# Issuing the sample-cache shift copies from ScalarE at the top of a layer

**Trace summary.** The page is one execution under the profiler, slowest core; times in us unless marked ns, Lnnn a source line. Parts: engine busy times, 40 slices in busy tenths (PEclk is TensorE's granted clock), DMA queues, the critical chain, the costliest instruction groups (busy, mean ns, idle before and its releaser), DMA issues.

```text
span 2184.3 us, 16427 instructions
## 1 busy us (share of the span) xinstructions
PE 1758.4 (80%) x5070; PEld 906.6 (42%) x5070; DVE 1145.6 (52%) x2784; ACT 531.4 (24%) x1717; POOL 831.6 (38%) x773
## 2 busy tenths in 40 slices
PE   7986987887776888778789688978778777787877
PEld 4545765333332333233245476753333333333333
DVE  1335034577776775444405431446777777644443
ACT  2123021322322222222220231122232222322222
POOL 2232002545443554544214210115544445454451
PEclk9995898989998998989989869989989999998898
DMA  4778537999999999999829693469999999999996
GB/s 144 252 230 296 171 96 267 390 421 420 420 421 420 395 421 421 420 421 421 359 86 304 191 336 111 167 240 420 420 420 420 421 413 421 421 421 421 421 421 255
DMA packets 142813, 739.06 MB, mean 338 GB/s; under 512 B 15662, under 2 KB 59139, under 8 KB 68229
## 3 DMA queue, kind: packets, MB, share of 16 engines
q0 software_dynamic: 94464, 639.20, 71.8%
q1 hardware_dynamic: 48260, 98.82, 13.8%
HBM read 733.07 MB, written 47.94 MB: 358 GB/s over the span
## 4 chain that ended last, share of the span: by engine, by line
PE 45%; DMA 38%; DVE 6%; ACT 6%; issue 2%; POOL 2%; ACTq 1%; DVEq 1%; SPq 0%; POOLq 0%
DMA arena<-peer_uv,idx 26%; PE bank L1040 19%; PE bank L1071 9%; DMA xt<-peer_uv,idx 8%; PE bank L1202 5%; PE bank L1187 4%; PE bank L1159 2%; DVE arena L836 2%; DMA wring<-peer_wq 2%; DMA wring<-w_in 1%; POOL arena L474 1%; ACT weight L520 1%; ACT diag L525 1%; DVE xt L836 1%; PE bank L1011 1%
## 5 line engine op out<-in xcount | busy, mean ns | idle before, releaser
L1040 PE MATMUL bank<-arena,diag 128*128 128x512 f32 x1536 | 737.9, 637 | 176.4 <-ACT diag L525 176.0
L474 POOL DMA_INDIRECT arena<-peer_uv,idx x384 | 473.2, 1232 | 731.1 <-PE bank L1040 404.8
L836 DVE SCALAR_TENSOR_TENSOR arena<-arena,xn 128x1024 f32<-128x1024 f32 x384 | 464.6, 1225 | 337.3 <-DMA arena<-peer_uv,idx 334.8
L1040 PEld LDWEIGHTS bank<-arena,diag 128*128 128x128 f32 x1536 | 305.2, 203 | 607.5 <-issue 361.6
L517 ACT ACTIVATE act<-hid 128x4 f32<-128x4 f32 x144 | 29.5, 205 | 957.1 <-DVE arena L836 663.0
L1071 PE MATMUL bank<-wring,xt 128*128 128x344 f32 (+1 forms) x768 | 227.4, 455 | 3.4 <-DMA wring<-w_in 3.4
L1040 PE MATMUL bank<-yt,diag 128*128 128x512 f32 x192 | 129.6, 812 | 117.7 <-ACT diag L525 117.5
L525 ACT ACTIVATE diag<-ident,weight 128x128 f32<-128x128 f32 x576 | 184.1, 390 | 10.4 <-PE bank L1040 0.3
L1040 PE MATMUL bank<-wring,diag 128*128 128x512 f32 x384 | 185.2, 627 | 0.0
L836 DVE SCALAR_TENSOR_TENSOR wring<-wring,xn 128x1024 f32<-128x1024 f32 x96 | 116.5, 1224 | 124.8 <-DMA wring<-peer_uv,idx 124.8
L474 POOL DMA_INDIRECT wring<-peer_uv,idx x96 | 123.8, 1290 | 133.2 <-ACT qf L652 72.9
(11 more groups left out here) (245 smaller groups left out, 1421.3 us busy)
## 6 DMA issues: line engine op xcount, KB each, us to landing
kvs<-cache_a_kv_w SPq DMA_DIRECT2D x16, 2044.0 KB, 32.2
wring<-w_in SPq DMA_DIRECT2D x16, 1376.0 KB, 8.7
wring<-peer_wq SPq DMA_DIRECT2D x16, 1024.0 KB, 5.4
arena<-cache_a_kv_w POOLq DMA_DIRECT2D x40, 256.0 KB, 6.1
wring<-w_out SPq DMA_DIRECT2D x8, 1024.0 KB, 5.4
kvs<-cache_a_kv_w SPq DMA_DIRECT2D x16, 508.0 KB, 27.3
qf<-qrows POOLq DMA_DIRECT2D x8, 768.0 KB, 7.1
scores<-qrows POOLq DMA_DIRECT2D x8, 768.0 KB, 7.9
```

The lines of the kernel that those rows point to most:

```text
L474: pool.indirect_dma_start(out=ring[j], out_offset=None, in_=io["peer_uv"], in_offset=bass.IndirectOffsetOnAxis(ap=idx[:, n:n + 1], axis=0) ...
L836: last = v.scalar_tensor_tensor(out=ring[j][:, 0:D], in0=ring[j][:, 0:D], scalar=1.0, in1=xn[:, i, :], op0=ALU.mult, op1=ALU.mult, accum_o ...
L1040: last = pe.matmul(bank[b0 + half][:, :], diags[:, n % 16, :], ring[n % SLOTS][:, D + 512 * half:D + 512 * half + 512], start=False, stop= ...
```

**Timings so far.**

| | before |
|---|---|
| median of 3 runs (lowest, highest) | 2198.57 us (2193.68, 2199.62) |
| the profiled execution, time / span | 2186.08 us / 2184.3 us |
| granted TensorE clock, mean | 0.904 |
| TensorE busy | 1758.4 us (80%) |
| VectorE busy | 1145.6 us (52%) |
| GpSimd busy | 831.6 us (38%) |
| ScalarE busy | 531.4 us (24%) |
| DMA | 739.06 MB, mean 338 GB/s |

**Reference program.**

```python
def _dilated_gather_sample(q, kv_new, kv_buf, bias_tab, window, dil):
    lb = kv_buf.shape[1]
    kv_all = jnp.concatenate([kv_buf, kv_new], axis=1)
    ...
    return o, lse, kv_all[:, -lb:]          # the shifted cache is an output

def _layer_sample(x, kv_bufs, conv_buf, rel_bias, lp):
    q, k, v, zb, gb, u, vc = _mixer_front(_rms(x, g_mix), w_in, q_g, k_g, cv_g)
    ...                                      # attention, convolution, gated MLP
    h = x + _merge_out(ya, yb, yc, w_out)
    y = h + _peer(_rms(h, g_ffn), pq, pk1, pk2, pu, pv)
```

**Modification.** The loop that issues the copies is taken out of SyncE's program and put into ScalarE's, behind the norm that opens a layer. It waits for nothing there but ScalarE's own order. The copies and the semaphore that they raise are the same.

```diff
@@ SyncE
                 sp.wait_ge(proj_done, 24 * l + 30)
                 stream(0, 1, W_OUT, w_out, h_done, 12 * l + 9, 3)
 
-                sp.wait_ge(qkv_done, l + 1)
-                for b in range(0, NB):
-                    for (win, _), src, dst in zip(GROUPS, ("cache_a_kv_w128", "cache_a_kv_w512", "cache_a_kv_w2048"),
-                                                  ("kvs128", "kvs512", "kvs2048")):
-                        s_ = io[src].rearrange("l b r k h d -> l b (r k h d)")[l, b, NT * 256:win * 256]
-                        d_ = io[dst].rearrange("l b r k h d -> l b (r k h d)")[l, b, 0:(win - NT) * 256]
-                        sp.dma_start(d_.rearrange("(q n) -> q n", q=16), s_.rearrange("(q n) -> q n", q=16)).then_inc(shift_out, 16)
                 stream(1, N_OUT // 2, W_OUT, w_out, h_done, 12 * l + 9, 3)
@@ ScalarE
             for l in range(0, DEPTH):
                 a.wait_ge(x_done, 3 * l + 3)
                 norm(l, 0)
+
+                for b in range(0, NB):
+                    for (win, _), src, dst in zip(GROUPS, ("cache_a_kv_w128", "cache_a_kv_w512", "cache_a_kv_w2048"),
+                                                  ("kvs128", "kvs512", "kvs2048")):
+                        s_ = io[src].rearrange("l b r k h d -> l b (r k h d)")[l, b, NT * 256:win * 256]
+                        d_ = io[dst].rearrange("l b r k h d -> l b (r k h d)")[l, b, 0:(win - NT) * 256]
+                        a.dma_start(d_.rearrange("(q n) -> q n", q=16), s_.rearrange("(q n) -> q n", q=16)).then_inc(shift_out, 16)
 
                 a.wait_ge(prep_ps, l + 1)
```

**Effect.** Change in run time: +4.5%.

The kernel became slower. With the copies at the top of the layer it takes 2293.53 us (median of 4 runs, 2286.82 to 2300.72); the kernel before took 2196.12 us beside it (4 runs, 2187.52 to 2199.62). The ratio is 1.045, with a 95% interval of 1.0402 to 1.0498: 97.4 us more. The profiled execution took 2296.88 us, with a span of 2295.1 us; before, the span was 2184.3 us.

A forecast was written before the change was run, and what follows sets the result against it. The prediction took TensorE in the input projection as the bound. Late weight loads (9 us) with issuing (1 us) made 10 us a layer, 20 in all: 2198.6 + 20 = 2218 us, range 2195 to 2268.

The forecast's parts named there:

- Where the kernel is bound: Top of a layer, input projection: TensorE sets the pace, 14.2 us a chunk; weight loads hide only within about 14 us.
- Nothing comes back at the old place: Attention and output projection, where copies ran from 172 us: what moving them frees is off the path, so no gain.
- ScalarE's issuing nearly hides: Layer top: ScalarE issues for about 16 us behind 28 us of TensorE work in free banks, costing 1 us.
- Three weight loads a layer, each 3 us late: Input projection beside the copies: weight loads take 17.1 us like small writes, adding 9 us a layer.
- The way to no slowdown: Input projection: engines serve weight loads promptly among long copies, each under 14 us; time stays about 2197 us; no separate chance.
- the way far up: Input projection: weight loads queue behind the copies, costing 25 us a layer or more; no separate chance given.

**Why the prediction was wrong.**

**Where the kernel is bound: right.** The prediction put the limit at the input projection, where TensorE needs 14.2 us a chunk and a weight load must land in that time. It did become the place of nearly the whole loss.

**Nothing comes back at the old place: right.** With the copies left out altogether the kernel took 2193.97 us, against 2193.1 us with them.

**ScalarE's issuing nearly hides: right.** It held ScalarE for 16 us; the next weight load was issued at 55.37 us in place of 53.35, 2 us later where 1 us was forecast. With SyncE issuing the same copies at the same moment the kernel was no faster, 2313.79 us.

**Three weight loads a layer, each 3 us late: wrong, and this step broke the forecast of 2218 us.** The load of the third chunk alone was 50 us late, in each layer: it landed in 61.9 us, where the loads before had a median of 8.9 us. The main cause of the slowdown is this wait: TensorE stood idle for weights for 3.4 us in both layers together before, and for 101.3 us after, and the kernel became 97.4 us slower. The direction and the place came from the right mechanism; the term for late weights was far too small, and with it the sum (20 us forecast).

The mistake was to carry a landing time from one transfer to another without looking at their packets. I had taken the 17.1 us of 128 KB writes of new keys and values, made beside the copies, as what a load of 1376 KB would need. That was the median of writes that landed in 2.8 to 30.9 us. In the trace such a write is 32 packets of 4 KB, two for each of the 16 DMA engines, and one more for the completion; a weight load is 64 and one. The trace of the kernel before held a better row, the packets of the copies (q1) and of GpSimd's small writes (q0) from 172 to 190 us (packets, MB, share of the engines' time):

```profile
q1 hardware_dynamic: 210, 5.49, 88.9%
q0 software_dynamic: 210, 0.30, 4.8%
```

The two queues were served one for one, a turn in 18 us x 16 / 210 = 1.37 us. For the 64 packets of a weight load this gives an estimate of 88 us, more than the roughly 70 us for which the copies ran (172 to about 241 us). So the load could be expected to land only about when the copies end, and it did: in the changed kernel 568 of its 1024 packets had been served by 105 us, when the copies were nearly through, and it landed at 117.3 us.

Behind it is how the engines share: between 75 and 95 us they served 252 packets of the copies, 251 of the weight load and 250 of GpSimd's tiny writes, in turn, while the bytes stood at 6.46 against 0.35 MB. A copy made of runs up to 65 KB so takes almost all of the bandwidth from a load made of runs of 1.4 KB. The test of it: with the weights loaded in runs of 11.0 KB, as many bytes at the same moment beside the same copies, the load landed in 20.7 us with over 10 MB of the copies still to pass, and the change cost 43.5 us (2233.45 us with the copies at the top of the layer, 2189.98 us with them at their old place) and not 97.4.

**The way to no slowdown that I gave, that the engines serve the loads promptly among long copies, is refuted**; the way far up, loads that queue behind the copies for 25 us a layer or more, was the right one, and was given too little weight.

Two things stay open. With the long weight packets turns make 12 of the load's 20.7 us; its first packets came only about 5 us after the issue, and no run isolates why. And the copies themselves were not tested in short packets: two attempts to cut them (3384.31 and 2334.9 us) held ScalarE in its issuing, so they say nothing on this.

**What to carry to other kernels.**

Before a bulk copy is moved into a stretch that streams weights, count packets, not bytes: beside it a load lands after about its packets on one engine, times the time of one turn of the queues, or soon after the bulk copy ends, if that comes first. Copies that nobody waits for belong where the chain holds no transfer; here that was the attention and the output projection, where leaving them out gained nothing that could be measured. A stream that must run beside bulk copies should be laid out in long contiguous runs.

**What the runs showed of the hardware.**

- Where queues compete, packets are shared out and not bytes: GpSimd's small writes behind the layer's start, 250 packets with 0.00 MB in 20 us, had as many packets served as the copies, and a 48 KB write behind them was waited for 31.7 us, about 4 us before.
- The shape of a copy decides how many engines carry it: with an outermost dimension of 73 the copy ran at 25 GB/s on 6.5% of the engines' time; with 16 the copies had run at over 300 GB/s.
- A DMA issue can hold its engine: 24 issues took 16 us with long packets and 71 us with pieces of 4.0 to 4.7 KB.
- The idle wait lowers TensorE's clock as well. The stretches of the kernel after around the wait (from and to in us, length; busy us of PE, PEld, DVE, ACT and POOL, with their instructions; granted clock, DMA share, GB/s):

```profile
53.00:67.00 14.00, 14.00 (x48) 7.54 (x48) 0.00 (x0) 3.00 (x12) 10.11 (x17) 1.00 0.93 306
67.00:117.00 50.00, 0.13 (x1) 0.00 (x0) 3.23 (x10) 1.18 (x3) 5.74 (x9) 0.53 0.98 326
117.00:134.00 17.00, 16.68 (x49) 9.11 (x50) 11.85 (x28) 1.16 (x3) 7.75 (x12) 0.86 0.81 278
```

The granted clock stood at 1.00 (2.4 GHz) while TensorE worked, fell to a mean of 0.53, near the lower level of 1.2 GHz, in the 50 us in which it had no work, and was 0.86 on average in the next chunk, which took 16.41 us where a chunk takes 14.28.
